# Latent attention with undivided probabilities, each pair's output multiplied by the turned reciprocals of its sums

### What is the reference?

```python
sc = jnp.einsum('bhqd,bhkd->bhqk', q_blk, kt,
                preferred_element_type=jnp.float32) * scale
mask = k_idx[None, :] <= q_idx[:, None]
p = jax.nn.softmax(jnp.where(mask, sc, -jnp.inf), axis=-1)
return jnp.einsum('bhqk,bhkd->bhqd', p.astype(vt.dtype), vt)
```

### Which lines change?

The probabilities stay undivided: the normalisation on ScalarE and the 128x1 reciprocals on VectorE are gone. Instead, for each pair:

- VectorE, in odd step 2p+3 and behind the copy of bank 5, writes a 128x128 tile of reciprocals straight into the pair's place in `AOT` (`pair_home`): 64 columns with the reciprocal of the first item's sums, 64 with that of the second's. Its input is the two sum columns, each repeated 64 times.
- TensorE, at the head of `pe_pair`, turns this tile into columns 128 to 255 of the bank of the other pair (`pair_bank(p)[1]`). It waits for the reciprocals and for the eviction of the pair before. In front of the products it waits in addition for ScalarE's copy of the pair before.
- ScalarE copies the turned tile back to `AOT`, in even steps, between the copy of bank 4 and the exp.
- VectorE's eviction multiplies the bank by this tile, in place of a copy.

```diff
+            def pair_sums(p):
+                k = 8 * (p % 4)
+                return sm[:, k + 2:k + 7:4].unsqueeze(2).to_broadcast([128, 2, 64])
...
             def pe_pair(p):
 
                 h, i = ITEMS[2 * p]
+                P.wait_ge(*ri_ok[p + 1])
+                P.wait_ge(*(o_ev[p] if p else bank[7]))
+                tr(pair_bank(p)[1], pair_home(p)).then_inc(iv_pe.up(), 1)
+                P.wait_ge(*(iv_ok[p] if p else bank[6]))
                 P.wait_ge(*pt0_ok[2 * p + 2])
                 P.wait_ge(*pt1_ok[long_before(2 * p + 2)])
-                if p >= 2:
-                    P.wait_ge(*o_ev[p - 1])
...
             def act_att():
...
-                        A.wait_ge(*ri_ok[k + 1])
-                        act.activation(PB[k % 2][:, 0:nk], PB[k % 2][:, 0:nk], ACT.Copy,
-                                       scale=smq(k)[3]).then_inc(pn_ok.up(), 1)
...
+                    if n >= 4 and n % 2 == 0:
+                        p = n // 2 - 2
+                        A.wait_ge(*iv_pe[p + 1])
+                        act.copy(pair_home(p), pair_bank(p)[1]).then_inc(iv_ok.up(), 1)
...
             def dve_att():
                 for n in range(NI + 3):
-                    if 1 <= n <= NI:
-                        _, _, rs, ri = smq(n - 1)
-                        V.wait_ge(*p_ok[n])
-                        dve.reciprocal(ri, rs).then_inc(ri_ok.up(), 1)
...
+                    if n >= 3 and n % 2:
+                        p = n // 2 - 1
+                        V.wait_ge(*p_ok[2 * p + 2])
+                        dve.reciprocal(pair_home(p).rearrange("p (z n) -> p z n", z=2), pair_sums(p)).then_inc(ri_ok.up(), 1)
                     if n >= 4 and n % 2 == 0:
                         p = n // 2 - 2
-                        h, i = ITEMS[2 * p]
                         V.wait_ge(*o_pe[p + 1])
-                        dve.tensor_copy(AOT[:, 2 * g + h // 2, 128 * i:128 * i + 128], PS[:, 6 + p % 2, 0:128]).then_inc(
-                            o_ev.up(), 1)
+                        V.wait_ge(*iv_ok[p + 1])
+                        dve.tensor_tensor(pair_home(p), pair_home(p), pair_bank(p)[0], ALU.mult).then_inc(o_ev.up(), 1)
```

More of the change, by code:

```diff
@@ L1259, in program @@
             bank[2], bank[3] = m_qt.last, m_kt.last
-            s_pe, t0_pe, t1_pe, o_pe = (by_pe(n) for n in ("s_pe", "t0_pe", "t1_pe", "o_pe"))
-            p_ok, pn_ok, pt0_ok = by_act("p_ok"), by_act("pn_ok"), by_act("pt0_ok")
+            s_pe, t0_pe, t1_pe, o_pe, iv_pe = (by_pe(n) for n in ("s_pe", "t0_pe", "t1_pe", "o_pe", "iv_pe"))
+            p_ok, pt0_ok, iv_ok = by_act("p_ok"), by_act("pt0_ok"), by_act("iv_ok")
             bias_ok, ri_ok, pt1_ok, o_ev = by_dve("bias_ok"), by_dve("ri_ok"), by_dve("pt1_ok"), by_dve("o_ev")
@@ L1269, in smq, with pair_bank, pair_home @@
                 return [sm[:, k + z:k + z + 1] for z in range(4)]
+            def pair_sums(p):
+                k = 8 * (p % 4)
+                return sm[:, k + 2:k + 7:4].unsqueeze(2).to_broadcast([128, 2, 64])
+            def pair_bank(p):
+                return PS[:, 6 + p % 2, 0:128], PS[:, 7 - p % 2, 128:256]
+            def pair_home(p):
+                h, i = ITEMS[2 * p]
+                return AOT[:, 2 * g + h // 2, 128 * i:128 * i + 128]
             def pe_att():
@@ L1289, in pe_att @@
                         i = ITEMS[k][1]
-                        P.wait_ge(*pn_ok[k + 1])
+                        P.wait_ge(*p_ok[k + 1])
                         P.wait_ge(*(pt0_ok[k] if k else m_rot[8]))
@@ L1318, in act_att @@
                 A.wait_ge(*m_tk[8])
-                for n in range(NI + 2):
-                    if 1 <= n <= NI:
-                        k = n - 1
-                        nk = 128 * (ITEMS[k][1] + 1)
-                        A.wait_ge(*ri_ok[k + 1])
-                        act.activation(PB[k % 2][:, 0:nk], PB[k % 2][:, 0:nk], ACT.Copy,
-                                       scale=smq(k)[3]).then_inc(pn_ok.up(), 1)
-                    if n >= 2:
+                for n in range(NI + 3):
+                    if 2 <= n <= NI + 1:
                         k = n - 2
@@ L1385, in program @@
             bank[4], bank[5], bank[6], bank[7] = pt0_ok[NI], pt1_ok.last, o_ev[NP - 1], o_ev[NP]
-            close(m_rot, m_kt, m_va, m_qt, s_pe, t0_pe, t1_pe, bias_ok, pt1_ok, pt0_ok, p_ok, pn_ok, ri_ok)
+            close(m_rot, m_kt, m_va, m_qt, s_pe, t0_pe, t1_pe, bias_ok, pt1_ok, pt0_ok, p_ok, ri_ok, iv_pe, iv_ok)
             if g == 0:
```

### What did one profiled run look like?

One profiled execution on the slowest core, in us unless ns is written; L12 is line 12 of the kernel. 1 busy time (PEld: TensorE's weight loads), 2 busy tenths in 40 slices (PEclk: granted clock), 3 DMA queues, 4 the chain that ended last, 5 costly groups with the idle time before them and its releaser, 6 DMA issues.

```text
span 2763.2 us, 33234 instructions
## 1 busy us (share of the span) xinstructions
PE 2647.0 (96%) x13274; PEld 2111.2 (76%) x13274; DVE 1850.2 (67%) x2413; ACT 1342.0 (49%) x1919; POOL 348.2 (13%) x222
## 2 busy tenths in 40 slices
PE   7999899998999999999999999999999799999998
PEld 3577666777888888876888877778888688877877
DVE  5777565478776777794453247443344899999998
ACT  3531777434222333354453356344433577777775
POOL 1000460000000000000000000000000265333333
PEclk9999999999999999999999999999999899999999
DMA  8311210023444966623001130210024899999996
GB/s 329 122 62 46 104 47 1 31 98 116 157 152 145 339 210 243 220 104 121 1 31 46 47 122 1 92 61 1 1 71 163 334 367 387 386 378 386 380 378 249
DMA packets 149362, 451.25 MB, mean 163 GB/s; under 512 B 16762, under 2 KB 50840, under 8 KB 124624
## 3 DMA queue, kind: packets, MB, share of 16 engines
q1 hardware_dynamic: 132944, 419.33, 41.2%
q0 software_dynamic: 16256, 29.71, 2.9%
HBM read 411.21 MB, written 62.93 MB: 172 GB/s over the span
## 4 chain that ended last, share of the span: by engine, by line
PE 69%; DMA 12%; DVE 10%; ACT 6%; issue 2%; POOL 1%; SPq 0%; POOLq 0%; DVEq 0%; ACTq 0%
PE PS L181 63%; PE PS L192 5%; DMA MR<-in_w_e_up 4%; DMA MR<-in_w_e_gate 3%; DMA MR<-in_w_e_down 3%; DVE ML L4129 2%; ACT MH L4124 1%; PE PS L643 1%; DMA BC<-xz,ST 1%; DVE BIG L503 0%; ACT BIG L1104 0%; DVE ST L509 0%; DVE WOP L1999 0%; DMA BIG<-in_w_ada 0%; DMA BC<-in_w_ada 0%
## 5 line engine op out<-in xcount | busy, mean ns | idle before, releaser
L4129 DVE TENSOR_TENSOR ML<-MR,MH 128x2048 fp32r<-128x2048 f32 x144 | 329.7, 2302 | 27.3 <-ACT MH L4124 26.4
L181 PE MATMUL PS<-MH,MX 128*128 128x512 f32 x1024 | 322.6, 396 | 11.2 <-DVE ML L4129 8.9
L4124 ACT CAST MH<-MR 128x2048 fp32r<-128x2048 f32 x144 | 275.3, 1914 | 90.5 <-DMA MR<-in_w_e_up 41.9
L181 PE MATMUL PS<-BIG 128*64 128x128 f32 (+12 forms) x1616 | 245.1, 350 | 16.7 <-DVE BIG L4451 4.9
L181 PEld LDWEIGHTS PS<-MH,MX 128*128 128x128 f32 x1024 | 189.9, 189 | 56.5 <-DVE ML L4129 16.6
L181 PEld LDWEIGHTS PS<-BIG 128*64 128x64 f32 (+5 forms) x1616 | 145.1, 165 | 78.2 <-issue 51.9
L181 PE MATMUL PS<-ML,MX 128*128 128x512 f32 x512 | 200.5, 392 | 0.0
L181 PE MATMUL PS<-WOP,T4R 128*128 128x512 f32 x672 | 155.0, 389 | 1.4 <-DVE WOP L2266 1.4
L181 PE MATMUL PS<-T1R,T2R 128*128 128x512 f32 x672 | 154.6, 389 | 0.0
L192 PE MATMUL PS<-CT,BIG 128*128 128x128 f32 (+3 forms) x1016 | 138.4, 275 | 15.1 <-ACT BIG L1332 5.1
L192 PEld LDWEIGHTS PS<-CT,BIG 128*128 128x128 f32 (+3 forms) x1016 | 116.7, 139 | 45.4 <-issue 14.3
(11 more groups left out here) (645 smaller groups left out, 6026.9 us busy)
## 6 DMA issues: line engine op xcount, KB each, us to landing
MR<-in_w_e_gate SPq DMA_DIRECT2D x50, 1024.0 KB, 19.4
MR<-in_w_e_up SPq DMA_DIRECT2D x48, 1024.0 KB, 18.9
MR<-in_w_e_down SPq DMA_DIRECT2D x46, 1024.0 KB, 19.4
BIG<-in_w_ff SPq DMA_DIRECT2D x32, 1024.0 KB, 7.3
BIG<-fz SPq DMA_DIRECT2D x28, 1024.0 KB, 5.0
fz<-BIG SPq DMA_DIRECT2D x48, 512.0 KB, 2.7
XR<-in_w_e_down SPq DMA_DIRECT2D x18, 1024.0 KB
BC<-in_w_ada SPq DMA_DIRECT2D x32, 512.0 KB, 3.5
```

What stands on the lines that cost most here:

```text
L181: ins = pe.matmul(o, l, r, start=(start and n == 0), stop=(stop and n == len(pairs) - 1), skip_group_check=True)
L4124: act.copy(cut_at(MH, i), raw(i)).then_inc(e.w_hi.up(), 1)
L4129: dve.tensor_tensor(cut_at(ML, i), raw(i), cut_at(MH, i).bitcast(F32), ALU.subtract).then_inc(e.w_lo.up(), 1)
```

### How fast was the old version?

| | us |
|---|---|
| median of 3 runs | 2763.46 |
| lowest and highest run | 2763.03, 2763.87 |
| span of the profiled execution | 2763.2 |
| TensorE busy | 2647.0 (96%) |
| VectorE busy | 1850.2 (67%) |
| ScalarE busy | 1342.0 (49%) |
| attention stage of group 0 | about 320 to 401 |
| attention stage of group 1 | about 428 to 508 |

### What happened to the run time?

The kernel needs nearly the same time, 0.15% more.

The changed kernel takes **2767.6 us** (median of 18 runs, 2763.46 to 2774.23) against 2763.41 us (18 runs beside them, 2758.34 to 2767.12): a ratio of 1.0015, 95% interval 1.0009 to 1.0021. It is 4.2 us slower, inside the 0.2% that the prediction called no change; the forecast was 2766.7 us and +3.2 us. The profiled execution has a span of 2761.6 us, shorter than the 2763.2 of before.

A forecast was written before the change was run, and what follows sets the result against it. The prediction took TensorE, busy 2647.0 of 2763.2 us, as the bound; +1.7 us in group 0 and +1.5 in group 1 gave +3.2, moving the median from 2763.46 to 2766.7 us, range 2762 to 2770.

The forecast's parts named there:

- starts of both groups: New transpose before pair 0, at granted clock 0.50: about 0.2 us lost in group 0, 0.1 in group 1.
- g0, pairs 0 to 8: Group 0, pairs 0 to 7: 33.05 us becomes 32.5, gain 0.55; the reciprocal fills the gaps.
- g1, pairs 0 to 4: Group 1, pairs 0 to 3: 12.12 us becomes 12.2, loss 0.06.
- two ends: Pairs 14 and 15 of each group wait for the reciprocal: 1.47 us lost per group, 2.9 in all.
- term (d): One 128x128 reciprocal per pair on VectorE: 0.95 us, with bounds of 0.35 and 1.4 us.
- two gaps of group 1: TensorE waits of 1.22 and 1.19 us behind cast and subtraction: 0.6 and 0.34 us back, together 0.93.
- loop of group 0: Pair end, eviction, rescaling, maximum, reciprocal, transpose, next pair: 4.39 us for pair 4 against 4.58 before; mean 4.04.
- ties: Dense pairs where the reciprocal is ready level with TensorE: 0.1 us, beside 1.3 us for 12 transposes.
- A cheap reciprocal (1): Wide reciprocal takes only 0.3 us because its operand is one number repeated: 2762 us; chance 0.12.
- a reciprocal held up by GpSimd (3): GpSimd's SBUF multiplications in group 0 hold half of sixteen reciprocals 1.1 us: 2772 us; chance 0.07.
- a dearer one (4): Wide reciprocal takes 1.2 us, costing more per column than narrow ones show: 2771.7 us; chance 0.05.
- The clock falling at the ends (2): TensorE's clock falls after the wait before pair 15, 1.7 to 3.4 us a fall: 2768.4 to 2770.1; chance 0.16.

The follow-up runs named there:

- experiment 5: Changed kernel with a reciprocal of only the two sum columns, repeated over 128 by a VectorE copy: 2767.1 us in the odd step, 2758.95 us in the even step.
- experiment 1: Changed kernel with the wide reciprocal of pair 15 moved ahead of the copy of bank 5, in step 33 alone: 2767.8 us.
- experiment 2: Changed kernel with every wide reciprocal moved from odd step 2p+3 to even step 2p+2, ahead of the eviction of the pair before: 2757.67 us.
- experiment 4: Changed kernel without any division: no reciprocals, added transposes or ScalarE copies of them, and a plain copy as eviction: 2753.7 us.
- Experiment 3: Changed kernel with each wide reciprocal computed twice in a row in its odd step: 2799.55 us.

### Why was the prediction right, step by step?

The prediction put the sum at +3.2 us; the stage gave +3.46 in the profiled execution and the medians +4.2. The terms, in us:

| term | predicted | profiled |
|---|---|---|
| starts of both groups | +0.3 | -1.26 |
| g0, pairs 0 to 8 | -0.55 | -1.08 |
| g1, pairs 0 to 4 | +0.06 | +0.72 |
| g1, pairs 4 and 5 | -0.93 | -1.21 |
| g1, pairs 6 and 7; pairs 8 to 12 of both | +1.4 | +1.88 |
| two ends | +2.9 | +3.06 |
| way to the projection | 0 | +1.35 |

**What held.** The deciding term (d), the reciprocal of 128x128 at 0.95 us, measured 0.94 us, 32 times. With the 128x2 of experiment 5 at 156 ns and the earlier trace rows, the widths of 2, 16, 32 and 128 columns lie near one line of 6.2 ns a column; repeating one number makes nothing cheaper, nor does it grow faster. The two ends cost what was summed, 1.53 against 1.47 each, and experiment 1 showed them to be the place of the reciprocal behind the copy: 1.02 back in each. The eviction, ScalarE's copy and the transpose (0.108 us each, from 8-13 of experiment 2 against experiment 4) were as priced. The two gaps of group 1 behave as told in kind: the one at the cast is gone, the one at the subtraction is 0.94 and now released by the reciprocal. In size the first gave 1.10 us where 0.6 was told, the second 0.11 where it was 0.34. For pair 4 the loop of group 0, worked out as 4.39, measured 4.38.

**What was mis-sized.** First, pairs 0 to 3 of group 1, by 0.66 us. I wrote that the interval 0-1 becomes 0.3 longer and 1-2 becomes 0.25 shorter. The first became 0.55 longer (2.92 us), the second did not change (2.93), and 2-3 became 0.24 longer. Without a rescaling, too, a loop closes over VectorE, in each of these pairs. The prediction had worked out this loop for group 0 only. TensorE's timeline and VectorE's for the pair that starts at 439.43:

```profile
439.43 1.50 PE L181 MATMUL PS<-BIG 128*64 128x128 f32 x10
440.77 0.39 PE L181 MATMUL PS<-CT 128*128 128x128 f32 x2
...
442.92 1.50 PE L181 MATMUL PS<-BIG 128*64 128x128 f32 x10
```

```profile
441.19 0.56 DVE L1369 TENSOR_REDUCE ST<-PS 128x1 f32<-128x384 f32 x1 [0.77 <-PE PS L181]
441.66 0.94 DVE L1380 RECIPROCAL BIG<-ST 128x128 f32<-128x128 f32 x1
```

The pair ends, the scores of the odd item get their mask (440.77), the maximum follows (441.19), then the reciprocal (441.66 to 442.60), then the transpose and the next pair (442.92): 3.49 us, against 3.07 without division. TensorE shows hardly a gap of its own here, since other work fills in; the loop is still what sets the pace. With the reciprocal ahead of this maximum (experiment 2) the interval is 3.18.

Second, the "ties" of the dense pairs, where the reciprocal is ready no sooner than TensorE: 0.1 us was allowed for all of them, and it is 0.26 for pair 6, 0.14 for pair 7 and 0.16 for pair 8 (4.74, 4.94 and 5.50 us against 4.48, 4.80 and 5.34 in experiment 2), some 0.7 in these terms, with pair 8 counted twice. 0.17 of it does not show in the sum, since pairs 6 and 7 had small gaps before too (9.22 us against 9.05 without division). Experiment 3 showed how thin the cover was behind them.

Third, the gain in group 0 came from elsewhere than predicted. The interval 0-1 fell from 3.93 to 3.03. The granted clock rose earlier (324 to 326 us at 0.85 where the earlier trace rows has 0.50), while in group 1, where the clock was full from 434 us on in before and all the way in after, the same interval grew by 0.55. So it was the clock, and not the change, that gave the 0.9. The other seven intervals together fell by 0.18 only, although the rescalings took 1.10 us in the mean instead of the 1.26 of the earlier trace rows. By the loop of the prediction, shorter rescalings should have given 1.3 more in all. One reason why they did not: pairs 6 and 7 take 4.74 and 4.94 us in group 1 as well, where nothing is rescaled. In these pairs the rescaling is not what holds TensorE, and the prediction allowed only some 0.2 for pairs 5 to 7.

**The rivals.** A cheap reciprocal (1), a reciprocal held up by GpSimd (3) and a dearer one (4) are ruled out by one row: 935 to 944 ns over both groups. (Two of their prices were loosely summed: 1.1 us in half of sixteen is 8.8, not 5, and 1.2 is 0.25 over 0.95, not 0.28.) The clock falling at the ends (2) happened in the profiled execution at one of two ends. After the wait of 1.64 us the last pair of group 1 ran mostly at the low level, and the prediction had named that as a sign that its number would be wrong:

```profile
506.00:508.00 2.00, 0.62 (x6) 0.38 (x4) 1.34 (x2) 0.59 (x1) 0.00 (x0) 1.00 0.00 0
508.00:510.00 2.00, 1.74 (x19) 1.62 (x21) 0.21 (x1) 0.27 (x1) 0.00 (x0) 0.73 0.04 8
510.00:512.00 2.00, 2.00 (x20) 1.63 (x16) 0.11 (x1) 0.00 (x0) 0.00 (x0) 0.50 0.00 0
```

It cost 1.35 us (5.50 instead of 4.15 to the projection), less than the 1.7 to 3.4 of the prediction. At the end of group 0, after the same wait, nothing fell; and between the groups 1.05 us came back that before had lost at 430 us. So in this execution the clock took 1.35 us and gave back 1.05 and 0.9. Against the prediction, the starts (1.56), pairs 0 to 8 of group 0 (0.53) and pairs 4 and 5 of group 1 (0.28) came out lower; pairs 0 to 3 of group 1 (0.66), the dense pairs (0.48), the ends (0.16) and the way to the projection (1.35) came out higher. These differences cancel to 0.28 us, and that they do is luck. What the experiments bear out is the cost of the reciprocal, what its place costs, and the transposes.

How often the fall comes at the end of group 1 over many executions was not measured; it may be the 1 us by which the medians exceed the predicted sum. The record leans that way: the mean granted clock is 0.9877 over the 18 runs of the changed kernel and 0.9883 over the 72 runs of before beside the experiments, and among runs of one kernel 0.001 less goes with some 1.7 us more. That makes about 1 us, an estimate; where in the program it is lost, these figures do not say. ScalarE, told to be 40 us less busy, is 35 less busy; that was not followed up.

### What carries over to other kernels?

Moving a division behind a matmul saves work on the elements but can widen the reciprocal: price it by its columns, one per element written, not by how many numbers differ, and put it where its engine would have waited anyway. Here the same instruction cost 10 us more in one step than in the step before. There, taking it of two columns only and filling the tile by a copy saved nothing more. And ask of a "free" instruction on an engine off the path not only who waits for it, but what is queued before and behind it in the loop that the bound engine closes.

### What did the runs show of the hardware that was not expected?

**A fast copy is exposed to GpSimd, a slow reciprocal is not.** On VectorE, with 128x128 fp32 from SBUF to SBUF: the copy takes 0.227 us alone and 0.844 in the mean (up to 2.19) beside GpSimd's multiplications, the reciprocal 0.94 both ways; the same copy from PSUM takes 0.292 both ways. The Trainium skill (SBUF — State Buffer, "SBUF: two separate sides") says that a VectorE instruction in a two-port mode and a GpSimd instruction exclude one another for their whole length. The trace agrees: the held copies last up to 2.19 us beside GpSimd multiplications of 2.35 us in the mean (L828, L830), the longest ends with such a multiplication, and the form that is quickest alone is the one that is held.

**A matmul can turn a column at the price of two transposes.** Two fp32 matmuls with 64 weight columns each, the weights being one column repeated, cost 0.11 us a pair more than the one transpose of 128x128 at 0.11, where I had expected 0.3.
